# Expert weights loaded as whole matrices, four loads multiplied together

### Which function is being tuned?

```python
def expert_block(args):                       # for each block of rows of one expert
    xb, e = args                              # w1, w3: (64, 1024, 512); w2: (64, 512, 1024)
    return (jax.nn.silu(xb @ w1[e]) * (xb @ w3[e])) @ w2[e]
...
kv = mem @ w_kv                               # (256, 1024) @ (1024, 512), for two layers
k, v = jnp.split(kv, 2, axis=-1)
```

### What does the change do?

Each load is now the whole w1, w3 or w2 matrix of one expert, 2 MB, with partition p holding eight consecutive rows (w1, w3) or four (w2), which is one contiguous run of 16 KB. TensorE waits for four loads, multiplies all contraction steps of w1 (then of w3, then of w2) over the four experts, and gives the four buffers back with the last instruction. The combination of group q - 1 stands between w1 and w3. The silu waits for w1 alone, and the gate waits for w3 as well. The two loads of each `w_mem_kv_2` layer become one of 2 MB, and the four of `a_w_s_2` become one; the memory tokens are turned with the matching order of rows.

```diff
--- before.py
+++ after.py
@@ -959,7 +959,8 @@
                 b3 = bs[c // 2].t[:, :].rearrange("p (c s) -> p c s", c=2)
                 for i in range(2):
                     last = pe.transpose(b3[:, i, t * P:(t + 1) * P],
-                                        m.kvmem[:, t * D + (c + i) * P:t * D + (c + i + 1) * P], m.ident[:, :])
+                                        m.kvmem[:, t * D:(t + 1) * D].rearrange("p (n k) -> p k n", k=8)[:, c + i, :],
+                                        m.ident[:, :])
                 if t == 1:
                     last.then_inc(*s["mem_turned"].up(c))
         A3 = m.rr[:, 0:128].rearrange("p (t n) -> p t n", t=2)
@@ -1350,25 +1351,20 @@
         self.route = self.route_views()
         w1, w3, w2 = T["w1"][0], T["w3"][0], T["w2"][0]
 
-        def experts(t):
-            return t.rearrange("p (e n) -> p e n", e=4)
-
-        def up_chunk(w, q, c):
-            return experts, w[4 * q:4 * q + 4].rearrange("e (p c r) n -> p e c (r n)", c=4, r=2)[:, :, c, :]
-
-        def down_chunk(q, r):
-            return experts, w2[4 * q:4 * q + 4].rearrange("e (p r) n -> p e r n", r=4)[:, :, r, :]
+        def whole(w, r):
+            return lambda t: t, w.rearrange("(p r) n -> p (r n)", r=r)
 
         chunks = []
         for q in range(NQ):
-            for c in range(4):
-                chunks += [up_chunk(w1, q, c), up_chunk(w3, q, c)]
+            four = range(4 * q, 4 * q + 4)
+            chunks += [whole(w[e], 8) for w in (w1, w3) for e in four]
             if q in (1, 2):
-                chunks += [cols(T["w_mem_kv_2"][q - 1], c)[0:2] for c in (0, S)]
+                chunks.append((lambda t: t.rearrange("p (c n) -> p c n", c=KT),
+                               T["w_mem_kv_2"][q - 1].rearrange("(p c) n -> p c n", c=KT)))
             if q == 3:
-                chunks += [(lambda t: t[:, 0:3 * P].rearrange("p (g s) -> p g s", g=3),
-                            T["a_w_s_2"][0, i:i + 3].rearrange("g t s -> t g s")) for i in range(0, 12, 3)]
-            chunks += [down_chunk(q, r) for r in range(4)]
+                chunks.append((lambda t: t[:, 0:12 * P].rearrange("p (g s) -> p g s", g=12),
+                               T["a_w_s_2"][0].rearrange("g t s -> t g s")))
+            chunks += [whole(w2[e], 4) for e in four]
         self.chunks_m = chunks
         self.own = [m.zb, m.yy]
 
@@ -1382,8 +1378,8 @@
             sp.dma_start(view(self.m.big[k]), src).then_inc(*ring[k].up(i, by=16))
         else:
             for j in range(2):
-                sp.dma_start(self.own[j].rearrange("p (e n) -> p e n", e=2), src[:, 2 * j:2 * j + 2]).then_inc(
-                    *ring[k].up(i, by=16))
+                n = slice(j * SLOT // 2, (j + 1) * SLOT // 2)
+                sp.dma_start(self.own[j], src[:, n]).then_inc(*ring[k].up(i, by=16))
 
     def get_m(self):
         i = self.at_m
@@ -1391,6 +1387,14 @@
         k = self.slot_m(i)
         self.pe.wait_ge(*self.s.ring_m[k].of(i))
         return (self.m.big[k] if k < NS else None), i
+
+    def get_four(self):
+
+        each = []
+        for _ in range(4):
+            w, i = self.get_m()
+            each.append(self.own if w is None else [w[:, 0:SLOT // 2], w[:, SLOT // 2:]])
+        return each, range(i - 3, i + 1)
 
     def last_m(self, place):
 
@@ -1518,7 +1522,7 @@
             also()
         xe = m.xT_e[n].rearrange("p (k n) -> p k n", k=8)
         if q > 1:
-            dve.wait_ge(*self.s["m_used"].of(("up", q - 2)))
+            dve.wait_ge(*self.s["m_used"].of(("up", q - 2, True)))
         for k0 in (0, 4):
             dve.wait_ge(*s_gathered.of((q, k0)))
             dve.tensor_tensor(xe[:, k0:k0 + 4, :], ps.of(("xe", q, k0))[:, :].rearrange("p (k n) -> p k n", k=4),
@@ -1567,21 +1571,19 @@
 
         def memory(layer):
             w, i = self.get_m()
-            w = by_cols(w)
+            w = w.rearrange("p (c n) -> p c n", c=KT)
             b = ps.take(("km", layer), s["m_kv_out"], ("k", layer))
             pe.wait_ge(*b.was)
             for j in range(2):
                 for c in range(KT):
                     last = pe.matmul(b.t[:, j * S:(j + 1) * S], w[:, c, j * P:(j + 1) * P], memT3[:, c, :],
                                      start=(c == 0), stop=(c == KT - 1))
-            last.then_inc(*used.up(i))
-            w, i = self.get_m()
-            w = by_cols(w)
+            last.then_inc(*used.up(("km", layer)))
             b = ps.take(("vm", layer), s["m_kv_out"], ("v", layer))
             pe.wait_ge(*b.was)
             for t in range(2):
                 for c in range(KT):
-                    last = pe.matmul(b.t[:, t * S:(t + 1) * S], memT3[:, c, t * P:(t + 1) * P], w[:, c, :],
+                    last = pe.matmul(b.t[:, t * S:(t + 1) * S], memT3[:, c, t * P:(t + 1) * P], w[:, c, S:2 * S],
                                      start=(c == 0), stop=(c == KT - 1))
             last.then_inc(*used.up(i, ("mem", layer)))
 
@@ -1592,22 +1594,16 @@
             h3 = ps.take(("h3", q), s["m_gated"], q, hold=True)
             pe.wait_ge(*h1.was)
             pe.wait_ge(*h3.was)
-            for c in range(4):
-                if q > 0:
-                    pe.wait_ge(*s["m_xe"].of((q, 0 if c < 2 else 4)))
-                for hb in (h1, h3):
-                    w, i = self.get_m()
-                    if w is None:
-                        ws = [self.own[e // 2].rearrange("p (e r n) -> p e r n", e=2, r=2)[:, e % 2] for e in range(4)]
-                    else:
-                        ws = [w.rearrange("p (e r n) -> p e r n", e=4, r=2)[:, e] for e in range(4)]
-                    for r in range(2):
-                        k = 2 * c + r
-                        for e in range(4):
-                            last = pe.matmul(hb.t[32 * e:32 * e + 32, :], xe[:, k, 32 * e:32 * e + 32], ws[e][:, r, :],
-                                             start=(k == 0), stop=(k == 7))
-                    last.then_inc(*used.up(i, ("up", q)))
-                if c == 1 and q > 0:
+            for hb in (h1, h3):
+                each, chunk = self.get_four()
+                for k in range(8):
+                    if q > 0:
+                        pe.wait_ge(*s["m_xe"].of((q, k // 4 * 4)))
+                    for e in range(4):
+                        last = pe.matmul(hb.t[32 * e:32 * e + 32, :], xe[:, k, 32 * e:32 * e + 32],
+                                         each[e][k // 4][:, k % 4 * 512:(k % 4 + 1) * 512], start=(k == 0), stop=(k == 7))
+                last.then_inc(*used.up(*chunk, ("up", q, hb is h3)))
+                if hb is h1 and q > 0:
                     combine(q - 1)
             ps.let(("h1", q))
             ps.let(("h3", q))
@@ -1621,25 +1617,25 @@
             if q in (1, 2):
                 memory(q - 1)
             if q == 3:
+                wsr, chunk = self.get_m()
                 for i in range(0, 12, 3):
-                    wsr, chunk = self.get_m()
                     b = ps.take(("ws", i), s["m_ws"], i)
                     pe.wait_ge(*b.was)
                     for j in range(3):
-                        last = pe.transpose(b.t[:, j * P:(j + 1) * P], wsr[:, j * P:(j + 1) * P], m.ident[:, :])
+                        last = pe.transpose(b.t[:, j * P:(j + 1) * P], wsr[:, (i + j) * P:(i + j + 1) * P], m.ident[:, :])
                     last.then_inc(*used.up(chunk, ("ws", i)))
             two = [ps.take(("y", q, h), s["m_y"], (q, h)) for h in range(2)]
             for b in two:
                 pe.wait_ge(*b.was)
             pe.wait_ge(*s["m_hT"].of(q))
+            each, chunk = self.get_four()
             for r in range(4):
-                w, i = self.get_m()
-                w = w.rearrange("p (e n) -> p e n", e=4)
                 for h, b in enumerate(two):
                     for e in range(4):
                         last = pe.matmul(b.t[32 * e:32 * e + 32, :], m.gT[:, r * P + 32 * e:r * P + 32 * e + 32],
-                                         w[:, e, h * 512:(h + 1) * 512], start=(r == 0), stop=(r == 3))
-                last.then_inc(*used.up(i, ("down", q)))
+                                         each[e][r // 2][:, r % 2 * D + h * 512:r % 2 * D + (h + 1) * 512],
+                                         start=(r == 0), stop=(r == 3))
+            last.then_inc(*used.up(*chunk, ("down", q)))
         combine(NQ - 1)
         bs = [ps.take(("z0", c), s["xT"], (0, "w", c // 2), hold=True) for c in range(0, KT, 2)]
         for t in range(2):
@@ -1659,7 +1655,7 @@
         act.wait_ge(*s["rounds"].of("all"))
         for q in range(NQ):
             n = q % 2
-            act.wait_ge(*s["m_used"].of(("up", q)))
+            act.wait_ge(*s["m_used"].of(("up", q, False)))
             if q > 0:
                 act.wait_ge(*s["m_gated"].of(q - 1))
             act.activation(m.sil, ps.of(("h1", q))[:, :], ACT.Silu).then_inc(*s["m_silu"].up(q))
@@ -1673,8 +1669,9 @@
```

(4 more changed lines are left out.)

### What does the profiler show before the change?

How to read it: one execution, slowest core, us unless ns; L and a number is a source line. 1 busy time by engine, 2 the same in 40 slices (tenths; PEclk the granted TensorE clock), 3 DMA queues, 4 the chain that set the end, 5 groups by cost and what they waited for, 6 DMA issues and landing times. The chain is left out here.

```text
span 1849.5 us, 21422 instructions
## 1 busy us (share of the span) xinstructions
PE 1426.7 (77%) x9510; PEld 969.8 (52%) x9510; DVE 605.7 (33%) x777; ACT 411.5 (22%) x551; POOL 59.7 (3%) x78
## 2 busy tenths in 40 slices
PE   7998877676666656566666566779899989979997
PEld 7987734142122212221212122258799979869996
DVE  5556601001000100010101010155754465674455
ACT  4554300000000000000000000044333335434432
POOL 3000000000000000000000000010200020020001
PEclk9998999997787888897878887789899989989999
DMA  9432789999999999999999999964555534336540
GB/s 304 139 137 108 301 347 401 406 404 403 409 409 410 409 409 409 409 409 409 409 409 409 409 409 409 393 213 140 186 189 194 183 114 160 115 131 203 191 160 24
DMA packets 206524, 540.13 MB, mean 292 GB/s; under 512 B 8576, under 2 KB 94944, under 8 KB 206432
## 3 DMA queue, kind: packets, MB, share of 16 engines
q1 hardware_dynamic: 205840, 537.18, 76.8%
q10 hardware_dynamic: 592, 1.58, 0.2%
HBM read 537.69 MB, written 1.05 MB: 291 GB/s over the span
## 5 line engine op out<-in xcount | busy, mean ns | idle before, releaser
L1607 PE MATMUL bank<-big,xe 128*32 128x512 f32 x2032 | 325.6, 774 | 242.2 <-DMA big<-in_w_dram 241.5
L260 DVE TENSOR_TENSOR lo<-raw,hi 128x2048 fp32r<-128x2048 f32 (+1 forms) x114 | 260.4, 2291 | 218.2 <-ACT hi L253 218.1
L1607 PEld LDWEIGHTS bank<-big,xe 128*32 128x32 f32 x2032 | 63.6, 126 | 495.0 <-DMA big<-in_w_dram 327.0
L101 PE MATMUL bank<-xT,hi 128*128 128x256 f32 x880 | 254.9, 290 | 17.0 <-DVE xT L1132 16.0
L102 PE MATMUL bank<-xT,hi 128*128 128x256 f32 x880 | 252.5, 287 | 0.0
L103 PE MATMUL bank<-xT,lo 128*128 128x256 f32 x880 | 252.3, 287 | 0.0
L253 ACT CAST hi<-raw 128x2048 fp32r<-128x2048 f32 (+1 forms) x114 | 216.0, 1901 | 53.3 <-PE bank L103 48.7
L1710 DVE TENSOR_TENSOR x<-bank,x 128x512 f32<-128x512 f32 x64 | 44.2, 691 | 543.5 <-PE bank L1565 543.5
L101 PEld LDWEIGHTS bank<-xT,hi 128*128 128x128 f32 x880 | 172.4, 196 | 21.1 <-DVE xT L1132 10.5
L102 PEld LDWEIGHTS bank<-xT,hi 128*128 128x128 f32 x880 | 172.6, 196 | 0.7
L103 PEld LDWEIGHTS bank<-xT,lo 128*128 128x128 f32 x880 | 172.4, 196 | 0.0
(11 more groups left out here) (333 smaller groups left out, 1732.2 us busy)
## 6 DMA issues: line engine op xcount, KB each, us to landing
big<-in_w_dram SPq DMA_DIRECT2D x191, 2048.0 KB, 24.1
raw<-in_w_ffn_in_dram SPq DMA_DIRECT2D x44, 1024.0 KB, 5.1
raw<-in_w_ffn_out_dram SPq DMA_DIRECT2D x22, 1024.0 KB, 4.9
raw<-in_w_in_dram SPq DMA_DIRECT2D x16, 1024.0 KB, 9.6
raw<-in_b_w_in_dram SPq DMA_DIRECT2D x10, 1024.0 KB, 5.1
raw<-in_w_mix_out_dram SPq DMA_DIRECT2D x8, 1024.0 KB, 8.8
raw<-in_a_w_in_dram SPq DMA_DIRECT2D x7, 1024.0 KB, 13.6
raw<-in_w_out_dram SPq DMA_DIRECT2D x4, 1024.0 KB, 4.8
```

What stands on the lines that cost most here:

```text
L101: self.matmul(out, ah, bl, start=start, stop=False)
L260: dve.tensor_tensor(self.lo_[i % NB][:, 0:k], self.raw_[self.slot(i)][:, 0:k], self.hi_[i % NB][:, 0:k].bitcast(F32), ALU.subtract).then_i ...
L1607: last = pe.matmul(hb.t[32 * e:32 * e + 32, :], xe[:, k, 32 * e:32 * e + 32], ws[e][:, r, :], start=(k == 0), stop=(k == 7))
```

### What were the times without the change?

| | |
|---|---|
| time, median of 3 runs | 1850.5 us (1849.86 to 1851.84) |
| the profiled execution's own time | 1850.86 us |
| its span in the profile | 1849.5 us |
| TensorE matmul busy | 1426.7 us (77%) |
| TensorE weight load busy | 969.8 us (52%) |
| VectorE busy | 605.7 us (33%) |
| ScalarE busy | 411.5 us (22%) |
| moved by DMA | 540.13 MB in 206524 packets, mean 292 GB/s |

### Faster or slower?

Run time went down by 1.1%.

The changed kernel takes 1830.5 us (median of 4 runs, 1828.07 to 1831.13) against 1851.2 us before: a ratio of 0.9885, with a 95% interval of 0.9868 to 0.9902, or 20.7 us less. Its profiled execution has a span of 1829.2 us, 20.3 us less than before.

What follows compares the result with a forecast made beforehand. The prediction took DMA to bound the expert stage: 38 us saved by a higher rate minus 21 us lost gives 17 us less, 1833 us, between 1814 and 1868 (faster 0.71, same 0.06, slower 0.23).

Steps and rivals of the forecast that it cites:

- The expert stage is bound by DMA: Expert stage, 600 to 700 us: DMA engines busy without a gap at 409 GB/s, TensorE multiplying 63% of the time.
- A fixed cost per run: Expert loads: each run costs a fixed time plus time per byte, extrapolated to 432 to 441 GB/s; about 426 taken.
- the reading of the 1 KB runs: Stretches mostly moving 1 KB runs: 308 GB/s at share 0.97, 192 at 0.57, scaled to 49 to 52 ns per run.
- 38 us saved: First refill to last landing: about 391 MB take 918 us at 426 GB/s instead of 956 at 409.
- 4 of them lost again where the memory weights hold buffers: Memory layers in the expert stage: they hold five buffers at once, giving 4 us of DMA gaps.
- 5 us lost at the first refill: Start of the expert stage: the first refill waits for four loads instead of one, about 5 us lost.
- 7 us lost behind the last landing: End of the expert stage: four loads multiplied behind the last landing instead of one, which took 1.9 us; 7 us more.
- 5 us lost at the first norm of the second block: Second block's start: a_w_in loads wait for the last w2 batch, sharing its buffers; norm some 5 us later.
- Otherwise the loads in flight cover a batch: Rest of the expert stage: three loads in flight, 15 of the 24 us to landing, cover a 7 to 10 us batch.
- The strongest way to the other side: Expert stage: rate limited by bytes stays at 409 GB/s, only losses remain, about 1871 us; chance of slower 0.23.
- The three losses at the ends: Both ends of the expert stage: 5 us at first refill, 7 behind the last landing, 5 at the norm.

### Why was the prediction right?

The main cause of the measured outcome is the length of the contiguous runs. With the changed kernel's expert loads cut back to runs of 4 KB, everything else of the change kept, the kernel took 1863.75 us and moved 408 GB/s; with runs of 16 KB it takes 1830.5 us at 426. That is 33 us of gain, against 12 us that the rest of the change costs (1863.75 against 1851.7 us before). The prediction was 1833 us. Its steps:

- *The expert stage is bound by DMA, so the rate decides.* Right. TensorE's multiplications of w1 and w3 were busy 286.9 us with 4 KB runs and 289.4 us with 16 KB runs, in kernels 33 us apart; the idle time that DMA ended, 285 and 261 us, went with the result.
- *A fixed cost per run, read from runs of 1 and 4 KB, gives 432 to 441 GB/s for 16 KB; about 426 was taken.* The mechanism is right, the extrapolation was too high, and the cut to 426, which no row gave, met the measurement; that it met it so closely is luck. Runs of 2, 4, 8 and 16 KB measured 386, 408, 420 and 426 GB/s, which is 9 ns for each run and 27.0 GB/s for its bytes on each of 16 engines. What failed is the reading of the 1 KB runs. It scaled 308 GB/s at a busy share of 0.97 to a share of 1.00 and got 52 ns, but where the kernel before moves 1 KB runs alone, the profile shows a share of 1.09, 348 GB/s and so 47 ns; scaled to 1.09, the 308 become 346 GB/s, also 47 ns. The other stretch, with 192 GB/s at 0.57 and 49 ns, was not followed. The Trainium skill, page "DMA: Bandwidth & Descriptors", section "Where 436 GB/s comes from", derives a ceiling of 435 GB/s over 16 ports. The line measured here ends at 16 x 27.0 = 432 GB/s, so 16 KB runs leave little to gain.
- *38 us saved between the first refill (the first expert load given out in the stage) and the last landing, 4 of them lost again where the memory weights hold buffers.* Nearly right, and a term is missing. That stretch is 37.7 us shorter, not 34. With expert loads in runs of 4 KB it took 962.3 us, with 16 KB 927.6: the longer runs brought 34.7 us, with 3.0 us of gaps (409 instead of 427 GB/s over 72 us) already in them. The other 3.1 us (965.4 before, 962.3 with 4 KB runs) are not clear of the spread between executions, but a gain is to be expected where the prediction put none: the memory weights (`w_mem_kv`) moved in runs of 1 KB at 348 GB/s before and come in runs of 16 KB now. At 47 ns for each of 4096 runs against 615 ns for each of 256, over 16 engines, that is an estimated 2.2 us. No run undid it alone.
- *5 us lost at the first refill, because four loads must be multiplied before a buffer is free.* Right: 7.1 us instead of 2.0 from the first multiplication to the first refill.
- *7 us lost behind the last landing, since four loads are multiplied there instead of one.* Right in size: 9.3 us instead of 1.9. But three more loads at the 1.9 us that it took from the trace are 5.8 us, not 7, and TensorE's clock, which closed the difference, was not in it. The batch began at a granted clock of 0.50, after a wait of 4.4 us, and took 9.34 us; with the last group's w2 loads put back to the old form the same 64 multiplications ran at 1.00 and took 7.07 us. So 2.3 of the 7.4 us lost are the clock's.
- *5 us lost at the first norm of the second block.* Right: from the last multiplication to the second block it takes 21.4 us instead of 16.8. The two loads of that block's first weights, a_w_in, whose casts stand before the norm, were given out at 1182.7 us before, while the last w2 loads were still on their way, and now wait for the last batch; ScalarE waits 5.3 us for them instead of 0.9. With the w2 loads of the last group alone put back to the old form, the second block started 7.7 us earlier and the kernel took 1819.2 us.
- *Otherwise the loads in flight cover a batch.* Nearly right: at 1000 to 1100 us the loads run at 427 GB/s, but at 600 to 700 us at 421, which was not followed.
- *The strongest way to the other side, the rate staying at 409 GB/s for 1871 us.* It did not happen. The changed kernel with 4 KB runs, at 408 GB/s, shows what it would have been, 1864 us.

The sum forecast 17 us less, the measurement is 20.7 us less. The three losses at the ends came to 5.1 + 7.4 + 4.5 = 17.0 us, as forecast; the difference lies in the stretch between first refill and last landing, where 34 us net were forecast and 37.7 came.

### What carries over to other kernels?

Where a stage is bound by DMA, look at the length of the contiguous runs as well as at the size of a load: here, from 4 to 16 KB at the same 2 MB per load, it was worth 4% of the rate. Batches that a longer run forces on the consumer did little to the middle of a stage that waits for DMA (408 GB/s with them and 409 without, at runs of 4 KB) and were paid at its two ends: 5.1 us at the first refill, 11.9 us from the last landing to the next block. So keep the long runs in the middle and let the last loads be multiplied one at a time: with the last group's w2 loads alone put back to the old form, the kernel went from 1830.5 to 1819.2 us. And before a rate is scaled up to a full busy share, find a stretch that is full: with runs of 1 KB the share read 1.09 there, not 1.00.

### What did the runs show of the hardware that was not expected?

- From 1 to 16 KB the time of a run is a straight line: 9 ns and 27.0 bytes a ns on each of 16 DMA engines. The loads are of 2 MB, those with runs of 1 KB of 1 MB. The Trainium skill, page "DMA: Bandwidth & Descriptors", section "Measured (HBM→SBUF, 128 partitions, SWDGE, issued from GpSimd)", advises loads of 1 MiB or more for 75% of the peak. The runs agree, the slowest of the 2 MB loads with 386 GB/s being at 89% of the line's 432; but at 2 MB each, these loads, issued from SyncE, still spread from 386 to 426 GB/s with the length of their runs.
- Between two depths of the queue the rate did not differ: with runs of 4 KB the loads took 24.1 us from issue to landing before and 16.9 us in the kernel with batches, at 409 and 408 GB/s. At these rates that is an estimated 4.7 and 3.3 loads of 2 MB in flight; fewer were not tried.
- Less busy time on TensorE did not shorten the kernel. The multiplications of w1 and w3 took 325.6 us before and 286.9 with batches and the same runs of 4 KB, those of w2 128.6 and 141.1, together 26 us less, and the kernel took 12 us more.
- The batch behind the last landing took 9.34 us when TensorE had waited 4.4 us for it, at a granted clock of 0.50 (1.2 GHz) for the first half of its 64 multiplications, and 7.07 us at 1.00 (2.4 GHz) when the wait was 0.9 us.
